# A two-block transformer forward on one core: weight splits and side sums put in another order

## The chip, the core and the metric

The kernel runs on one NeuronCore of a Trainium2 chip. Its engines run side by side and each takes its own instructions in order: TensorE (PE: matmuls; PEld: its weight loads), VectorE (DVE), ScalarE (ACT), GpSimd (POOL, here an issuer of DMAs) and SyncE (SP, the issuer of the weights' DMAs). They meet only in semaphores. The metric is the device time of one execution in microseconds.

## The reference

The reference is a forward pass of two blocks over 256 tokens of width 1024, with 256 context tokens. The first block has two layers. The change lies in its first layer: retention in four heads (forward and backward) on tokens and context, and the gated convolutional FFN behind it.

```python
def first_block(...):
    for l in range(DEPTH):
        shm, scm, gm, shf, scf, gf = ada_mod(c, ada_w[l], ada_b[l])
        cshm, cscm, cgm, cshf, cscf, cgf = ada_mod(c_ctx[None, :], ada_w[l], ada_b[l])
        ...
        if l % N_MIXERS == 0:
            yx, yc = retention_mixer(ux, uc, ret_w_in[i], ret_w_out[i], ret_decay_f[i], ret_decay_b[i], not last)
...
def retention_mixer(hx, hc, w_in, w_out, logit_f, logit_b, need_ctx):
        q, k, v, gf, gb = jnp.split(u @ w_in, [hdk, 2 * hdk, 2 * hdk + hdv, 2 * hdk + 2 * hdv], axis=-1)
...
        y = (jax.nn.silu(gf) * merge_heads(head_norm(of)) + jax.nn.silu(gb) * merge_heads(head_norm(ob)))
        return y.astype(dt) @ w_out
...
def conv_ffn(u, w_up, conv_w, conv_b, w_down):
    val, gate = jnp.split(u @ w_up, 2, axis=-1)
    return (jax.nn.silu(dwconv3(gate, conv_w, conv_b)) * val) @ w_down
```

`ada_mod` multiplies two condition vectors by a matrix of 1024 by 6144 in each layer. Most of these products aren't needed at the start; the kernel computes them on the side, during the first layer.

## The kernel before

**Three products for one.** A float32 weight is split into a high part and the rest: ScalarE copies the raw weight to `wh` (L1521), VectorE subtracts it (`wl`, L2243). TensorE multiplies high by high, high by low and low by high (`three`, L569 to L571).

**Steps and units.** A dense step is one product of 1024 by 512 for all 512 rows. It has four units (`SLOTS`), each of 24 matmuls. `raw`, `wh` and `wl` have four slots, one for each unit of a step. So slot j of the next step can be split only when TensorE has used unit j of this step, and unit 3 only when the step is over. `split(units=...)` does one or more units; the splits run one step ahead. The load of a slot of `raw` starts when VectorE has split it (`lo_done`).

**The retention's loop.** Each of the four heads h has four steps d = 4h to 4h + 3: queries and keys, values, forward gate, backward gate. Steps alternate between the lower banks of PSUM (`main`) and the upper ones (`side`). While one half takes a step, the small products of the heads use the other half. TensorE's own list (L860 to L923) puts these small products behind units: at j == 0, 1 and 2 of `dense_tokens`. The first of a step waits for `emptied`, which VectorE raises by a tiny memset (`tick`, L2262) when the last step has been read out by both engines. A step's read-out is, in turn: `rotate(h)` on VectorE (queries and keys turned by position, L2483), a copy of the values (L2579 on VectorE), `silu_gate` on ScalarE (L1710) for each gate. The small products are `turn_y` (the gated rows turned for the output projection, L850), `turn_q` (L825), `score_tiles` (L834), `attend` (L841). `gate(n, side)` on VectorE multiplies what is attended by the gate and its norm; it waits for ScalarE's squares and root (`rms_attended`), raises `gated`, and for the backward direction adds both.

**The sums on the side.** VectorE also computes the late `ada_mod` products: `sum_unit(u)` takes one piece of 128 rows of the matrix (512 KB, loaded by POOL into a ring of two, `aring`; the load of u waits until u - 2 is summed, L3286) and adds it into two rows, in two instructions (L2304; L2306 for the first piece of a row). `sum_slot(d, j)` is sum 4(d - 1) + j, four in each step 1 to 14. `add_rows` on TensorE (L783) adds the partitions up; `turn_mods` (L792) and `take_mods` bring the row to columns.

**The up projection.** Behind the output projection come 11 steps i of the FFN's up projection (`dense_features`). Read-out i (`read_ffn`, L2688 and L2695: convolution taps on VectorE, silu on ScalarE, product on VectorE) raises `emptied`. A step waits for the read-out of the step two before it, but in steps 3, 5, 7 and 8 the second unit is followed by a wait for the read-out of the step just before. In steps 1 to 6 VectorE does four more sums each, u = 56 + 4(i - 1).

The order of all this is written out by hand in each engine's list; nothing plans it.

## Time and profile before

| | us |
|---|---|
| median of 3 runs | 1898.94 (1897.3 to 1900.46) |
| the profiled execution | 1900.46 |
| its span | 1898.7 |
| TensorE busy in it | 1804.6 (95%) |
| VectorE busy | 1142.8 (60%) |
| ScalarE busy | 841.9 (44%) |
| granted TensorE clock, mean | 0.981 |

The span is the time from the first to the last instruction. Busy times say how much an engine works, not who is waited for. The retention's steps lie between 60 and 504 us of the span, the output projection up to 605, the up projection's steps 1 to 7 between 634 and 791. TensorE's busy time is modelled, since its matmuls overlap: a matmul of 512 columns is shown with 0.39 us and starts 0.23 us behind the one before it.

### The profile page before, as it was taken

Reading aid. Unit: us, or ns where it says so; the run is one execution under the profiler, and the core shown is the slowest. Engines: PE = TensorE matmul, PEld = TensorE weight load, DVE = VectorE, ACT = ScalarE, POOL = GpSimd, SP = SyncE. Lnnn points to the kernel's source line nnn. Section 1 sums busy time; section 2 is a strip of 40 time slices with the busy share of each in tenths; the row PEclk is TensorE's granted clock in tenths of the full one; section 3 lists DMA queues with packets and bytes.
Section 4 is the critical chain, followed back from the end, with each engine's and each line's share of the span. In section 5 each row is a group of like instructions: output and inputs, shape, how many; then the busy total and the mean of one; then the engine's idle time right before and its main releaser. Section 6 shows DMA issues by size and latency. Waiting matters only on the chain.

```text
span 1898.7 us, 26235 instructions
## 1 busy us (share of the span) xinstructions
PE 1804.6 (95%) x9865; PEld 1505.9 (79%) x9865; DVE 1142.8 (60%) x1523; ACT 841.9 (44%) x1211; POOL 86.9 (5%) x164
## 2 busy tenths in 40 slices
PE   5999999999999999999989998899989988989997
PEld 3877767778688888888878886899889966779986
DVE  2766757666367688544356554666655674765554
ACT  3334243342456423233255554565555545554453
POOL 3000101101000111000000000000010000000000
PEclk8999999999999999999999998899999998999999
DMA  8644544545265466333213221455554443545662
GB/s 294 197 150 132 171 149 148 158 130 171 73 242 177 142 212 187 117 86 111 99 43 129 85 90 55 155 178 177 199 166 152 155 146 100 186 135 177 182 194 100
DMA packets 150910, 282.38 MB, mean 149 GB/s; under 512 B 12652, under 2 KB 78308, under 8 KB 150689
## 3 DMA queue, kind: packets, MB, share of 16 engines
q1 hardware_dynamic: 133344, 220.54, 36.3%
q0 software_dynamic: 17472, 60.57, 10.3%
q8 instruction: 63, 1.03, 0.2%
q14 instruction: 31, 0.25, 0.0%
HBM read 276.83 MB, written 4.23 MB: 148 GB/s over the span
## 4 chain that ended last, share of the span: by engine, by line
PE 83%; DVE 8%; ACT 5%; DMA 2%; issue 2%; POOL 0%; SPq 0%; ACTq 0%; DVEq 0%; POOLq 0%
PE ps L569 24%; PE ps L570 23%; PE ps L571 23%; PE ps L841 4%; DVE wl L2243 2%; PE ps L834 1%; ACT wh L1521 1%; DMA arena<-in_norm_g 1%; PE ps L705 1%; PE ps L1126 1%; DMA raw<-in_ada_w 1%; PE ps L1107 1%; PE ps L783 1%; PE ps L718 0%; PE ps L614 0%
## 5 line engine op out<-in xcount | busy, mean ns | idle before, releaser
L2243 DVE TENSOR_TENSOR wl<-raw,wh 128x1024 fp32r<-128x1024 f32 (+1 forms) x388 | 454.4, 1181 | 394.0 <-ACT wh L1521 391.2
L1521 ACT ACTIVATE wh<-raw 128x1024 fp32r<-128x1024 f32 (+1 forms) x388 | 393.0, 1022 | 620.9 <-PE ps L571 600.8
L569 PE MATMUL ps<-uh,wh 128*128 128x256 f32 (+1 forms) x1216 | 381.7, 314 | 7.3 <-DVE spare L2265 7.3
L569 PE MATMUL ps<-wh,uh 128*128 128x512 f32 (+2 forms) x960 | 369.2, 385 | 13.2 <-issue 8.9
L570 PE MATMUL ps<-ul,wh 128*128 128x256 f32 (+1 forms) x1216 | 379.8, 312 | 0.0
L571 PE MATMUL ps<-uh,wl 128*128 128x256 f32 (+1 forms) x1216 | 379.5, 312 | 0.0
L570 PE MATMUL ps<-wl,uh 128*128 128x512 f32 (+2 forms) x960 | 355.8, 371 | 0.0
L571 PE MATMUL ps<-wh,ul 128*128 128x512 f32 (+2 forms) x960 | 355.2, 370 | 0.0
L569 PEld LDWEIGHTS ps<-uh,wh 128*128 128x128 f32 x1216 | 233.5, 192 | 22.4 <-issue 7.0
L571 PEld LDWEIGHTS ps<-uh,wl 128*128 128x128 f32 x1216 | 233.6, 192 | 12.6
L570 PEld LDWEIGHTS ps<-ul,wh 128*128 128x128 f32 x1216 | 233.5, 192 | 12.4
L569 PE MATMUL ps<-wh,ah 128*128 128x512 f32 x584 | 230.6, 395 | 4.9 <-DVE wl L2243 2.2
L569 PEld LDWEIGHTS ps<-wh,uh 128*128 128x128 f32 x960 | 183.3, 191 | 56.9 <-issue 25.9
L570 PE MATMUL ps<-wl,ah 128*128 128x512 f32 x584 | 228.3, 391 | 0.0
L571 PE MATMUL ps<-wh,al 128*128 128x512 f32 x584 | 228.2, 391 | 0.0
L570 PEld LDWEIGHTS ps<-wl,uh 128*128 128x128 f32 x960 | 183.3, 191 | 33.7 <-issue 5.3
L571 PEld LDWEIGHTS ps<-wh,ul 128*128 128x128 f32 x960 | 183.1, 191 | 31.1
L2304 DVE SCALAR_TENSOR_TENSOR arena<-arena,cvec 128x1024 f32<-128x1024 f32 x140 | 173.7, 1282 | 8.4 <-DVE res L2540 0.5
L569 PEld LDWEIGHTS ps<-wh,ah 128*128 128x128 f32 x584 | 110.3, 189 | 31.0 <-issue 7.3
L571 PEld LDWEIGHTS ps<-wh,al 128*128 128x128 f32 x584 | 110.2, 189 | 23.3
L570 PEld LDWEIGHTS ps<-wl,ah 128*128 128x128 f32 x584 | 110.4, 189 | 22.8 <-issue 0.5
L841 PE MATMUL ps<-res,arena 128*128 128x512 f32 x160 | 72.5, 600 | 3.0 <-DVE res L2540 2.1
(301 smaller groups left out, 1500.8 us busy)
## 6 DMA issues: line engine op xcount, KB each, us to landing
raw<-in_ffn_w_up SPq DMA_DIRECT2D x176, 256.0 KB
arena<-in_ada_w POOLq DMA_DIRECT2D x80, 512.0 KB, 4.1
raw<-in_w_in SPq DMA_DIRECT2D x60, 512.0 KB
raw<-in_ret_w_in SPq DMA_DIRECT2D x48, 512.0 KB
raw<-in_ffn_w_down SPq DMA_DIRECT2D x40, 512.0 KB
raw<-in_ret_w_out SPq DMA_DIRECT2D x32, 512.0 KB
raw<-in_w_up SPq DMA_DIRECT2D x32, 512.0 KB
raw<-in_w_down SPq DMA_DIRECT2D x32, 512.0 KB
```

Of the source, the lines that this page charges most:

```text
L569: pe.matmul(o, lh, rh, start=first, stop=False)
L570: pe.matmul(o, lh, rl, start=False, stop=False)
L571: return pe.matmul(o, ll, rh, start=False, stop=last)
L705: pe.matmul(o, ident[:, :], ident[:, :], start=True, stop=True)
L783: mm = pe.matmul(ps[32 * x:32 * x + 32, half + 3, 0:256], select[:, c, :], sums[q][:, c, x * 256:(x + 1) * 256], start=c == 0, stop=c == 1)
L834: mm = pe.matmul(o, qkt[:, 2 + f, k * P:(k + 1) * P], qkt[:, f, 0:n], start=f == 0, stop=f == 1)
L841: mm = pe.matmul(ps[:, half + t % 2, :], v0[:, c:c + P], vres[:, k, :], start=n == 0, stop=n == len(reads[t]) - 1)
L1107: mm = pe.matmul(ps[:, b + c, :], dqt[r, h, t * P:(t + 1) * P], dkt[r, h, :], start=True, stop=True)
L1126: mm = pe.matmul(ps[:, heads_v + h, t * P:(t + 1) * P], dpt[:, h, k, t * P:(t + 1) * P], dvs[i % 2][:, k, h * P:(h + 1) * P], start=k == 0 ...
L1521: T.mark(act.activation(wh[:, j, 0:size], raw[:, j, 0:size], ACT.Copy), hi_done)
L2243: T.mark(vec.tensor_tensor(wl[:, j, 0:size], raw[:, j, 0:size], wh[:, j, 0:size], ALU.subtract), lo_done)
L2304: ins = vec.scalar_tensor_tensor(out=o, in0=w, scalar=c32[:, k, c:c + 1], in1=o, op0=ALU.mult, op1=ALU.add)
```

## The change

The order of calls changes on three engines; no instruction's work changes.

- TensorE: the y turn of the first pair (`turn_y(0, ...)`) goes to the banks `side` instead of `side + 2`. It now waits for both backward gates (`gated` 4h) at its place, behind the third unit; the same wait ahead of the next step is gone.
- ScalarE and VectorE: the split of unit 3 for the next step stands ahead of the read-out of the step that ended, and no longer behind it.
- VectorE: the sums are one behind each split instead of partly in pairs. So the fourth one of a step stands behind split 3, and ahead of the read-out. In the up projection the same holds for steps 1 to 6, and in steps 3 and 5 three sums stand behind split 2.

```diff
@@ tensor
                         elif j == 2:
-                            turn_y(0, side + 2)
+                            pe.wait_ge(gated, 4 * h)
+                            turn_y(0, side)
                 if h:
                     y_taken(2 * h - 1)
-                    pe.wait_ge(gated, 4 * h)
@@ scalar
-            split(units=range(0, 3))
             for h in range(RH):
                 if h:
                     silu_gate(sgb)
-                    split(units=range(3, 4))
                     split(units=range(0, 1))
...
-                    take_y(2 * h - 2, side + 2)
+                    take_y(2 * h - 2, side)
+                    split(units=range(3, 4))
+                else:
+                    split()
                 hb = step_full()
                 T.mark(act.activation(qk[:, 2:4, :], ps[:, hb + 2:hb + 4, :], ACT.Copy), act_evac)
-                split(units=range(3, 4))
...
+                split(units=range(3, 4))
                 hb = step_full()
                 T.mark(act.activation(vres[:, 0:2, :], ps[:, hb:hb + 2, :], ACT.Copy), act_evac)
-                split(units=range(3, 4))
-                split(units=range(0, 3))
+                split()
                 silu_gate(sgf)
-                split(units=range(3, 4))
...
+                ahead(range(3, 4))
             silu_gate(sgb)
-            split_rows(0, 0, range(3, 4))
@@ vector
                     split(units=range(0, 1))
                     sum_slot(d, 0)
+                    gate(4 * h - 2, side)
+                    split(units=range(1, 2))
                     sum_slot(d, 1)
-                    gate(4 * h - 2, side)
+                    gate(4 * h - 1, side)
+                    split(units=range(2, 3))
                     sum_slot(d, 2)
-                    split(units=range(1, 2))
+                    take_y(2 * h - 2, side)
+                    split(units=range(3, 4))
                     sum_slot(d, 3)
-                    gate(4 * h - 1, side)
-                    take_y(2 * h - 2, side + 2)
-                    split(units=range(2, 3))
+                else:
+                    split()
                 rotate(h)
-                split(units=range(3, 4))
...
+                split(units=range(3, 4))
                 sum_slot(d + 1, 3)
                 hb = step_full()
                 T.mark(vec.tensor_copy(vres[:, 2:4, :], ps[:, hb + 2:hb + 4, :]), vec_own)
                 close()
-                split(units=range(3, 4))
...
+                split(units=range(3, 4))
                 sum_slot(d + 2, 3)
                 step_full()
                 close()
-                split(units=range(3, 4))
...
+                sum_slot(d + 3, 2)
+                ahead(range(3, 4))
+                sum_slot(d + 3, 3)
             step_full()
             close()
@@ vector, up projection
-                    if i < 7 and i not in (3, 5):
+                    if i in (3, 5, 7):
+                        split(units=range(1, 3))
+                        take_mods(6 + i // 2, main)
+                        if i < 7:
+                            sum_unit(u)
+                            sum_unit(u + 1)
+                    else:
                         sum_unit(u)
-                    split(units=range(1, 2))
...
                     if i < 7:
                         sum_unit(u + 2)
+                    split(units=range(3, 4))
+                    if i < 7:
                         sum_unit(u + 3)
-                    split(units=range(3, 4))
```

VectorE at the end of step 4h, ahead of the rotation (L2490 and on), for heads 1 to 3. L2540 is the end of a backward gate, L2481 the y read-out, L2243 a split, L2304 a sum:

```order
 L2540 TENSOR_TENSOR res<-res,arena 128x1024
+L2243 TENSOR_TENSOR wl<-raw,wh 128x1024
+L2304 SCALAR_TENSOR_TENSOR arena<-arena,cvec 128x1024 x2
 L2481 COPY arena<-ps 128x2x256
 L2243 TENSOR_TENSOR wl<-raw,wh 128x1024
+L2304 SCALAR_TENSOR_TENSOR arena<-arena,cvec 128x1024 x2
 L2490 TENSOR_TENSOR arena<-ps,arena 128x512
 L2494 TENSOR_TENSOR arena<-ps,arena 128x4x64 x2
```

The split and the sum between the y read-out and the rotation are those of unit 3 and of `sum_slot(d, 3)`.

VectorE at the end of a value step, ahead of the copy of the values (L2579 before, L2577 in the changed kernel) and the memset for `emptied` (L2265):

```order
+L2304 SCALAR_TENSOR_TENSOR arena<-arena,cvec 128x1024 x2
+L2243 TENSOR_TENSOR wl<-raw,wh 128x1024
+L2304 SCALAR_TENSOR_TENSOR arena<-arena,cvec 128x1024 x2
+L2577 COPY res<-ps 128x1024
+L2265 MEMSET spare 1x1
 L2243 TENSOR_TENSOR wl<-raw,wh 128x1024
```

The last split ahead of the copy is unit 3's, which stood behind the memset before.

VectorE in the up projection, steps 3 and 4 of the changed kernel (L2321 is `take_mods`, L2689 and L2696 the read-out):

```order
L2243 TENSOR_TENSOR wl<-raw,wh 128x1024 x3
L2321 TENSOR_TENSOR mcol<-ps,bcol 128x2x8
L2306 TENSOR_SCALAR arena<-arena,cvec 128x1024 x2
L2304 SCALAR_TENSOR_TENSOR arena<-arena,cvec 128x1024 x4
L2243 TENSOR_TENSOR wl<-raw,wh 128x1024
L2304 SCALAR_TENSOR_TENSOR arena<-arena,cvec 128x1024 x2
L2689 SCALAR_TENSOR_TENSOR arena<-ps,fcol,arena 128x2x255 x4
```

Before, the first sum of this step stood ahead of `take_mods`, and the split just ahead of the read-out:

```order
L2243 TENSOR_TENSOR wl<-raw,wh 128x1024 x2
L2306 TENSOR_SCALAR arena<-arena,cvec 128x1024 x2
L2304 SCALAR_TENSOR_TENSOR arena<-arena,cvec 128x1024 x2
L2243 TENSOR_TENSOR wl<-raw,wh 128x1024
L2321 TENSOR_TENSOR mcol<-ps,bcol 128x2x8
L2304 SCALAR_TENSOR_TENSOR arena<-arena,cvec 128x1024 x4
L2243 TENSOR_TENSOR wl<-raw,wh 128x1024
L2688 SCALAR_TENSOR_TENSOR arena<-ps,fcol,arena 128x2x255 x4
```

Two sums and a split moved: one sum row now stands between the last split and the read-out.

## Rows read from the trace of the kernel before

Times are in microseconds from the start of the span. `arena` holds most buffers, `res` the gate products, `spare` the memset's target.

**Rows 1.** Page: TensorE busy us, share of the span, instructions.
```profile
PE 1804.6 (95%) x9865; PEld 1505.9 (79%) x9865; DVE 1142.8 (60%) x1523; ACT 841.9 (44%) x1211; POOL 86.9 (5%) x164
```

**Rows 2.** Waits of PE, 60 to 830: engine, line, releaser: total us, times, longest.
```profile
PE ps L841 <- DVE res L2540: 2.1, 4, 0.5
```

**Rows 3.** PE in order of time: start us, us, line, operation, operands, count.
```profile
188.83 1.03 PE L850 MATMUL ps<-ident,res 128*128 128x128 f32 x8
...
214.98 1.67 PE L834 MATMUL ps<-arena 128*128 128x256 f32 x7
...
242.09 1.07 PE L783 MATMUL ps<-arena,pick 128*32 128x256 f32 x16
...
733.39 1.07 PE L783 MATMUL ps<-arena,pick 128*32 128x256 f32 x16
```

**Rows 4.** ScalarE in order of time, two ends of steps (brackets: idle before, releaser).
```profile
236.80 1.28 ACT L1710 ACT_TABLE_LOAD   x1 [4.36 <-PE ps L571]
...
722.68 1.06 ACT L1521 ACTIVATE wh<-raw 128x1024 fp32r<-128x1024 f32 x1 [4.38 <-PE ps L571]
```

**Rows 5.** VectorE in order of time, head 1: rotation and value read-out.
```profile
187.83 0.06 DVE L2265 MEMSET spare<- 1x1 f32 x1
...
211.15 0.06 DVE L2265 MEMSET spare<- 1x1 f32 x1
211.80 1.23 DVE L2243 TENSOR_TENSOR wl<-raw,wh 128x1024 fp32r<-128x1024 f32 x1 [0.59 <-ACT wh L1521]
213.13 2.48 DVE L2304 SCALAR_TENSOR_TENSOR arena<-arena,cvec 128x1024 f32<-128x1024 f32 x2
```

**Rows 6.** ScalarE, VectorE and PE in order of time, end of head 3.
```profile
507.83 0.41 ACT L1583 ACTIVATE ah<-arena 128x256 fp32r<-128x256 f32 x1
...
507.21 0.06 DVE L2265 MEMSET spare<- 1x1 f32 x1 [6.32 <-ACT arena L1710]
...
507.33 0.70 PE L841 MATMUL ps<-res,arena 128*128 128x512 f32 x1 [0.87 <-DVE spare L2265]
```

**Rows 7.** ScalarE, VectorE and PE in order of time, second backward gate of head 0.
```profile
173.19 0.29 ACT L1690 ACTIVATE st<-st,epsc 128x2 f32<-128x2 f32 x1
...
175.40 0.16 DVE L2532 RECIPROCAL st<-st 128x2 f32<-128x2 f32 x1
177.03 1.22 DVE L2540 TENSOR_TENSOR res<-res,arena 128x1024 f32<-128x1024 f32 x1
...
177.04 1.03 PE L850 MATMUL ps<-ident,res 128*128 128x128 f32 x8
```

**Rows 8.** VectorE in order of time, up projection.
```profile
669.06 2.48 DVE L2304 SCALAR_TENSOR_TENSOR arena<-arena,cvec 128x1024 f32<-128x1024 f32 x2
...
677.36 2.48 DVE L2304 SCALAR_TENSOR_TENSOR arena<-arena,cvec 128x1024 f32<-128x1024 f32 x2 [0.46 <-DVE arena L2304]
...
697.54 0.17 DVE L2321 TENSOR_TENSOR mcol<-ps,bcol 128x16 f32<-128x16 f32 x1
...
704.05 2.85 DVE L2688 SCALAR_TENSOR_TENSOR arena<-ps,fcol,arena 128x510 f32<-128x510 f32 x4
...
708.02 1.22 DVE L2695 TENSOR_TENSOR arena<-arena,ps 128x1024 f32<-128x1024 f32 x1 [1.13 <-ACT arena L1857]
```

**Rows 9.** Windows of 10 us: length, PE busy, granted clock, DMA share, GB/s.
```profile
1176.50:1186.50 10.00, 8.35 (x27) 0.66 0.00 0
...
1149.13:1159.13 10.00, 10.00 (x37) 0.83 0.26 84
1564.45:1574.45 10.00, 9.21 (x40) 0.83 0.28 90
1644.98:1654.98 10.00, 10.00 (x44) 1.00 0.70 230
```

**Rows 10.** PE in order of time, with the idle time before.
```profile
1176.50 1.09 PE L1135 MATMUL ps<-ident,arena 128*128 128x128 f32 x4 [4.26 <-DVE arena L2844]
...
1644.98 0.47 PE L569 MATMUL ps<-wh,ah 128*128 128x512 f32 x1 [2.24 <-DVE wl L2243]
```

More of the change, by code:

```diff
@@ L2541, in gate @@
                                              sgb[:, 2 * pair:2 * pair + 2, :], ALU.add), gated)
-            split(units=range(0, 3))
             for h in range(RH):
-                def ahead(units):
-                    split(units=units) if h < RH - 1 else split_rows(0, 0, units)
                 d = 4 * h
@@ L2568, in _ @@
                 sum_slot(d + 1, 0)
-                sum_slot(d + 1, 1)
+                split(units=range(1, 2))
                 take_qkt(2 * h, main)
-                split(units=range(1, 2))
                 if h:
                     take_mods(2 * h - 1, main)
+                sum_slot(d + 1, 1)
+                split(units=range(2, 3))
+                take_qkt(2 * h + 1, main)
                 sum_slot(d + 1, 2)
-                take_qkt(2 * h + 1, main)
-                split(units=range(2, 3))
+                split(units=range(3, 4))
                 sum_slot(d + 1, 3)
@@ L2587, in _ @@
                 decay((2,), side)
+                split(units=range(1, 2))
                 sum_slot(d + 2, 1)
-                split(units=range(1, 2))
                 vec.wait_ge(scored, 2 * h + 2)
                 decay((3,), side)
+                split(units=range(2, 3))
                 sum_slot(d + 2, 2)
-                split(units=range(2, 3))
+                split(units=range(3, 4))
                 sum_slot(d + 2, 3)
@@ L2596, in _, with ahead @@
                 close()
-                split(units=range(3, 4))
+                def ahead(units):
+                    split(units=units) if h < RH - 1 else split_rows(0, 0, units)
                 ahead(range(0, 1))
                 sum_slot(d + 3, 0)
-                sum_slot(d + 3, 1)
                 gate(4 * h, main)
-                sum_slot(d + 3, 2)
                 ahead(range(1, 2))
                 take_mods(2 * h, main)
-                sum_slot(d + 3, 3)
+                sum_slot(d + 3, 1)
                 gate(4 * h + 1, main)
                 ahead(range(2, 3))
+                sum_slot(d + 3, 2)
+                ahead(range(3, 4))
+                sum_slot(d + 3, 3)
             step_full()
             close()
-            split_rows(0, 0, range(3, 4))
             split_rows(0, 1, range(0, 1))
```

16 lines of the change are left out of this document (5 added, 11 removed).

## The prediction

> **What bounds the kernel now.** I read the page's busy shares, then the waits of TensorE in the stretch that the change touches (60 to 830 us), then each engine in order of time there. TensorE is busy 1804.6 of 1898.7 us [rows 1]. In that stretch the four waits for a gate's end are 2.1 us together [rows 2], and the rest is of that size. So the stretch has no idle time worth winning, and the question is only whether the new order makes TensorE wait. TensorE runs units of 24 matmuls; behind the first unit of a step stands its first small product, behind a wait on `emptied` (all read-out of the step before is done). These products start at 188.83, 214.98 and 242.09, without a wait [rows 3]. The VectorE memsets that release them run at 187.83 and 211.15 [rows 5]. How long a signal takes shows where TensorE does wait for it: memset at 507.21, product at 507.33, so 0.12 us [rows 6]. Slack at the head rotation is 188.83 - 187.83 - 0.12 = 0.88 us; at the value read-out 214.98 - 211.15 - 0.12 = 3.71 us.
>
> **The common delay.** The splits and weight sums are the same in number as before. What changes is who stands first when a step ends. Unit 3's split can't start earlier than the step's end, since it reuses the slot that the last unit read. Before, the read-out went first; now ScalarE's high part, VectorE's low part and then one `sum_slot` do. VectorE runs in order, so a read-out behind them is late by 1.06 (ScalarE, [rows 4]) + 0.03 (signal) + 1.23 (low part, [rows 5]) + 0.10 + 2.48 (one sum of two instructions, [rows 5]) + 0.10 = 5.0 us. The two hops of 0.10 are the gap between the low part's end, 213.03, and the sum's start, 213.13. In the old order VectorE was idle at these moments, so nothing hides the 5.0 us but the slack.
>
> **Part by part.**
> - Rotation, heads 1 to 3: late by 5.0 us, slack 0.88, so TensorE waits 4.12 us each, 12.4 us. Head 0 has no sum there, only a split: 5.0 - 2.58 = 2.42, less 0.88, 1.5 us. Behind the waiting product stand the turn of y, the next unit and all that follows, and ScalarE and VectorE wait for these in turn: the delay is kept.
> - Value read-out, all four heads: 5.0 - 3.71 = 1.29 us each, 5.2 us.
> - The forward gate's read-out (silu): here ScalarE is the long side. The old chain starts at 236.80 [rows 4]. The silu is now 1.06 us later but VectorE's memset comes only after its sum, at 236.80 + 5.0 = 241.8; TensorE asks for it at 242.09 - 0.12 = 241.97 [rows 3]. Slack 0.15, so nothing, and 0.2 each if I am a little off; the backward gate's silu ends the same kind of step in the same way. Seven such places: 0 taken, 1.5 at the most.
> - Head 3's end: there TensorE already waits for the silu, since its next unit is half as long [rows 6]. The split of one weight unit and one activation unit now goes first: 1.06 + 0.41, less some 0.2 of overlap, 1.3 us.
> - The `gated` wait moved ahead of the y turn: it asks for the second backward gate at 177.04; before, that gate ended at 177.03 + 1.22 = 178.25. Unchanged in time, this would cost 1.3 us, three times. But one sum less stands ahead of it. It can start once ScalarE's root is there, 173.19 + 0.29 = 173.48, and takes 178.25 - 175.40 = 2.85 us, so it ends at 176.4 [rows 7]. Cost nothing; the cover is 0.7 us. The removal of the same wait from the start of the next step gains nothing: it was met at 178.25, a unit (10.7 / 2, some 5.4 us) ahead of that start. Both y turns now use the same banks, which asks no more than these waits.
> - The first block's up projection, steps 1 to 6: the product's read-out now stands behind split 3 and a sum, and in steps 3 and 5 the first sums wait for split 2. In step 3 VectorE does sum 64 (1.42 us long, first of its row) behind the small addition that ends at 697.71, so until 699.2, then sum 65; then it must wait for the operand of sum 66. The ring has two slots, so this load starts when sum 64 ends. How long it takes shows where one was late: a sum ended at 669.06 + 2.48, the one two further started at 677.36, 5.8 us [rows 8]. The nearest other figure is a load of about 4.8 us, if that wait was an unlucky one. From 705.0 (or 704.0): sum, split, sum 6.1; read-out 5.2 (704.05 to 708.02 + 1.22); then four pairs of split and sum at 1.23 + 2.48, 14.9; then the next read-out 5.2. That is 736.4 (or 735.4), and if each later sum waits for its operand too, 738.0. TensorE wants it at 733.39 [rows 3]. So 2.1 to 4.6, I take 3.0 us, near the middle, as the row is one of several loads; and again at step 7: 6.0 us. Step 2, whose read-out is wanted at step 3's second unit: done 5.0 + 5.2 = 10.2 us behind the step's end, wanted 733.39 - 722.68 = 10.7 us behind it [rows 3, 4], so nothing.
>
> **The clock.** All of this stretch runs at the higher clock. Later in the program TensorE is idle six times for 3.59 to 5.04 us (one of 4.26 is shown, [rows 10]); in the 10 us behind each the granted clock was 0.66 to 0.83 (both ends shown, [rows 9]): 1.2 GHz for a part of them, and 10 x (1 - clock) = 1.7 to 3.4 us lost, 2.6 in the mean of the six. After 2.33 to 2.77 us (four, one shown) it was 0.83 to 0.85, 1.6 us lost. After 2.24 us and less it stayed at 1.00 [rows 9, 10]. The rotation's waits leave TensorE idle for some 4.0 us: 3 times 2.6, 7.8 us, between 0 and 10.2. The two in the up projection leave some 2.9 us: 3.2 us, or nothing if they are 2.1. The value read-out's 1.1 and head 3's 2.1 cost nothing more.
>
> The Trainium skill (TensorE: Matmul & The Clock Gate, section "HAM oscillation — how this bites in real kernels") says that gaps in TensorE's work make the gate fall back to half rate, and that the time lost is half of the time so spent. By that rule the sum is the one below, and without it it would be 11.0 us less. By that rule, the trace agrees: rows 9 show 0.66 over 10 us, which is 6.8 us at half rate and 3.4 lost.
>
> **Sum.** 12.4 + 1.5 + 5.2 + 1.3 + 6.0 + 7.8 + 3.2 = 37.4 us. The profiled execution took 1900.46 us (its span 1898.7 and 1.8 around it), so 1937.9. The median of the runs shown is 1898.94, so the forecast is 1936 us, 2.0% slower.
>
> **Rivals.**
> 1. The waits come but the clock doesn't fall. For it: in this stretch everything around the gap is dense work, unlike the places of rows 9. Against it: all ten idles of 2.33 us or more behind 60 us had a fall behind them. Time: 37.4 - 11.0 = 26.4, 1925 us.
> 2. More waits than I count: seven silu places at 0.2, three y turns at 1.2 (if the sum before the gate is held up by its load), the up projection at 4.6 each. 37.4 + 1.4 + 3.6 + 3.2 = 45.6, 1944.5 us. For it: slacks of 0.15 and 0.7 are thin. Against it: the sums now come one to a unit of 5.4 us, so their loads have more time than before.
> 3. Not slower: the delay is absorbed later. This needs a later wait that runs on its own time, such as the weights' DMA; TensorE would then find them ready and wait less, and 1899 us stays. The point that decides is whether some stream runs ahead of TensorE by more than the delay. Against it: each slot's load starts only when VectorE has split the slot, and that waits for TensorE, so all streams shift with it. For it: only that the gate products' load at the end of the block is long. If even the waits of rows 2 went, 2.1 us would be won; nothing in the new order removes them, since they hang on ScalarE's squares and root.
> 4. The order does not bind: the read-out would be done by an engine that has time to spare (VectorE is idle 3.7 us ahead of the rotation). But that idle time lies before the step's end and can't be used, since both the split and the sum's place are behind it. This too would give 1899 us.
>
> **How the numbers follow.** Forecast with clock falls 0.65, rival 1 0.2, rival 2 0.1, rivals 3 and 4 together 0.05. The likeliest's own range, from the clock's 1.7 to 3.4 each and the up projection's 2.1 (no fall) to 4.6, is 1928 to 1942: 26.4 - 1.8 (two times 0.9 less) + 5.1 = 29.7 at the low end, 26.4 + 3.2 + 10.2 + 3.2 = 43 at the high one. The range to hold 8 in 10 reaches down to rival 1 with its low ends and up to rival 2: 1920 to 1945. Below 0.2% (3.8 us, about what a measurement of this kernel can tell from none) on either side: faster 0.02, same 0.03, slower 0.95.
>
> **What the changed profile would show.** TensorE's waits gain a group on the VectorE memset of `emptied`: three of about 4.0 us ahead of the y turn, one of about 1.4 at head 0, four of about 1.1 us ahead of the scores, and one on the memset at head 3's end of 2.1 instead of 0.87; two of about 2.9 us ahead of the small products of `add_rows` in the up projection. The granted clock is under 1.00 in windows right behind the three long ones. The VectorE rows between a step's end and its read-out are split, sum, then read-out, with no gap. I am wrong if the sum stands behind the read-out in time, if the memset-to-product slack at the rotation was larger than 0.88, or if later waits shrink by what these add.

## The result and the profile after

| | us |
|---|---|
| changed kernel, median of 4 runs | 1932.49 (1931.06 to 1933.24) |
| kernel before, 4 runs beside it | 1898.47 (1897.3 to 1900.46) |
| ratio, 95% interval | 1.0171 (1.0158 to 1.0183) |
| profiled execution of the changed kernel | 1935.22, span 1933.4 |
| granted TensorE clock, mean | 0.976 (before 0.981) |

The change makes the kernel 1.7% slower. The two profiled executions differ by 1935.22 - 1900.46 = 34.8 us. The page's first part of the changed kernel, in the columns of [rows 1]:

```profile
PE 1814.3 (94%) x9865; PEld 1509.4 (78%) x9865; DVE 1143.3 (59%) x1523; ACT 844.0 (44%) x1211; POOL 86.9 (4%) x164
```

The counts of instructions are those of before. TensorE's busy time grew by 9.7 us, although it runs the same matmuls: the same work at a lower clock. The rest is idle time. The waits of TensorE from 60 to 870 us (line, releaser: total us, times, longest), to be held against [rows 2]:

```profile
PE ps L850 <- DVE spare L2265: 11.7, 3, 3.9
PE ps L783 <- DVE arena L2696: 5.3, 2, 3.9
PE ps L834 <- DVE spare L2265: 4.2, 4, 1.1
PE ps L841 <- DVE spare L2265: 2.3, 1, 2.3
...
PE ps L841 <- DVE res L2540: 2.1, 4, 0.6
PE ps L569 <- DVE spare L2265: 1.3, 1, 1.3
```

Only the last but one was there before with that size. The others are, from the top: the rotation of heads 1 to 3, the up projection, the value read-out of all four heads, head 3's end (0.87 of it old, [rows 6]), and the rotation of head 0. VectorE at the rotation of head 1, in order of time (start, us, line, operation; brackets: idle before and its releaser):

```profile
188.21 1.23 DVE L2243 TENSOR_TENSOR wl<-raw,wh 128x1024 fp32r<-128x1024 f32 x1 [1.94 <-ACT wh L1521]
189.54 2.48 DVE L2304 SCALAR_TENSOR_TENSOR arena<-arena,cvec 128x1024 f32<-128x1024 f32 x2
192.05 0.69 DVE L2490 TENSOR_TENSOR arena<-ps,arena 128x512 f32<-128x512 f32 x1
...
196.12 0.06 DVE L2265 MEMSET spare<- 1x1 f32 x1
```

and ScalarE and TensorE there:

```profile
187.12 1.06 ACT L1521 ACTIVATE wh<-raw 128x1024 fp32r<-128x1024 f32 x1 [4.80 <-PE ps L571]
...
196.34 1.09 PE L850 MATMUL ps<-ident,res 128*128 128x128 f32 x8 [3.88 <-DVE spare L2265]
```

ScalarE's high part starts when the step's last matmul has been read, VectorE's low part follows it, then the sum, then the rotation, with no gap. From 187.12 to 192.05 that is 4.93 us in which nothing of the read-out happens. TensorE stands still for 3.88 us of it. Windows of 10 us behind the long waits (length, PE, PEld, DVE, ACT and POOL busy, then granted clock, DMA share and GB/s):

```profile
196.00:206.00 10.00, 9.66 (x53) 7.14 (x54) 3.39 (x6) 1.19 (x3) 0.53 (x1) 0.83 0.38 118
320.00:330.00 10.00, 9.27 (x50) 6.93 (x51) 3.77 (x7) 0.98 (x2) 0.53 (x1) 0.83 0.43 129
445.00:455.00 10.00, 9.89 (x48) 7.23 (x49) 3.31 (x5) 0.98 (x2) 0.53 (x1) 0.74 0.37 111
643.00:653.00 10.00, 9.65 (x67) 9.42 (x68) 5.59 (x10) 4.87 (x11) 0.00 (x0) 0.83 0.01 2
765.00:775.00 10.00, 10.00 (x45) 7.29 (x46) 2.19 (x2) 1.34 (x3) 0.00 (x0) 0.70 0.33 105
815.00:825.00 10.00, 10.00 (x56) 8.01 (x49) 3.01 (x4) 1.51 (x3) 0.00 (x0) 1.00 0.37 108
```

The first three are the rotation, the fourth is a place between the output and the up projection, the last two are the up projection's two waits. A window at 0.83 has 1.7 us lost, 10 x (1 - 0.83).

The account, each term from the lines above (the clock's from the windows):

| place | forecast, us | profile after, us |
|---|---|---|
| rotation, heads 1 to 3 | 12.4 | 3 x 3.88 = 11.6 |
| rotation, head 0 | 1.5 | 1.3 |
| value read-out | 5.2 | 4.2 |
| head 3's end | 1.3 | 2.3 - 0.87 = 1.4 |
| up projection | 6.0 | 5.3 |
| clock at the rotation | 7.8 | 1.7 + 1.7 + 2.6 = 6.0 |
| clock in the up projection | 3.2 | 3.0 |
| clock at 643 us | - | 1.7 |
| sum | 37.4 | 34.5 |

The sum lies next to the 34.8 between the two profiled executions, but partly by luck. The same matmul, one behind an idle time of 5 us, in before and in after:

```profile
985.17 0.55 PE L569 MATMUL ps<-wh,uh 128*128 128x512 f32 x1 [5.04 <-issue]
...
1021.00 0.77 PE L569 MATMUL ps<-wh,uh 128*128 128x512 f32 x1 [5.03 <-issue]
```

Up to there the change has cost 1021.00 - 985.17 = 35.8 us, 1.3 more than the table has. About 1 us comes back behind it, where the order is the same but the clock falls at other places (one later matmul stands at 1705.08 in before and at 1739.82 in after, 34.7 us apart). The median of after is 1932.49 and its profiled execution, the slowest, 1935.22, so by the medians the loss is 34.0 us.

### The profile page after: what moved, and what is told of

Its sections match the earlier page's. It is cut to its first block, busy times and chain, and to the rows that moved or that the text cites. A ratio compares the mean times of both kernels' runs of the same rounds, so it can differ in the third digit from the quotient of the medians.

```text
span 1933.4 us, 26228 instructions
## 1 busy us (share of the span) xinstructions
PE 1814.3 (94%) x9865; PEld 1509.4 (78%) x9865; DVE 1143.3 (59%) x1523; ACT 844.0 (44%) x1211; POOL 86.9 (4%) x164
## 4 chain that ended last, share of the span: by engine, by line
PE 76%; DVE 12%; ACT 6%; DMA 3%; issue 3%; POOL 0%; DVEq 0%; ACTq 0%; SPq 0%; POOLq 0%
PE ps L569 22%; PE ps L571 21%; PE ps L570 21%; PE ps L841 4%; DVE wl L2243 3%; DVE arena L2304 2%; ACT wh L1521 1%; PE ps L834 1%; DMA raw<-in_ada_w 1%; DMA arena<-in_norm_g 1%; PE ps L1126 1%; DMA arena<-in_ada_w 1%; PE ps L705 1%; PE ps L1107 1%; PE ps L783 1%
## 5 line engine op out<-in xcount | busy, mean ns | idle before, releaser
L2243 DVE TENSOR_TENSOR wl<-raw,wh 128x1024 fp32r<-128x1024 f32 (+1 forms) x388 | 454.4, 1181 | 464.9 <-ACT wh L1521 462.5
L569 PE MATMUL ps<-wh,uh 128*128 128x512 f32 (+2 forms) x960 | 369.9, 385 | 16.1 <-issue 8.8
L2304 DVE SCALAR_TENSOR_TENSOR arena<-arena,cvec 128x1024 f32<-128x1024 f32 x140 | 173.6, 1281 | 14.7 <-DMA arena<-in_ada_w 7.7
L841 PE MATMUL ps<-res,arena 128*128 128x512 f32 x160 | 72.8, 602 | 4.4 <-DVE spare L2265 2.3
```

Of the source, the lines that this page charges most:

```text
L569: pe.matmul(o, lh, rh, start=first, stop=False)
L841: mm = pe.matmul(ps[:, half + t % 2, :], v0[:, c:c + P], vres[:, k, :], start=n == 0, stop=n == len(reads[t]) - 1)
L2243: T.mark(vec.tensor_tensor(wl[:, j, 0:size], raw[:, j, 0:size], wh[:, j, 0:size], ALU.subtract), lo_done)
L2304: ins = vec.scalar_tensor_tensor(out=o, in0=w, scalar=c32[:, k, c:c + 1], in1=o, op0=ALU.mult, op1=ALU.add)
```

## The experiments

In all of them "after" is the changed kernel and "before" the one it was made from. Each group of runs had its own runs of before beside it, so differences against before are the firmest, and those between two changed kernels are taken between ratios or between profiled executions. A profile is of one execution; medians are of 4 to 11, so the two needn't agree to a microsecond. Where a part's worth is read from profiles, it is read between the same two matmuls. The theory, A in nearly all: TensorE waits at the places named, for the read-outs that are late by a split and a sum, and the falls of its clock come from these waits and cost some 11 us more. The rivals: the clock has nothing to do with them, or other moved sums carry the loss.

### Rotation, undone in the changed kernel

```diff
@@ ScalarE, heads 1 to 3; head 0: split() -> split(units=range(0, 3))
                     take_y(2 * h - 2, side)
-                    split(units=range(3, 4))
                 hb = step_full()
                 T.mark(act.activation(qk[:, 2:4, :], ...
+                split(units=range(3, 4))
@@ VectorE, the same for head 0
                     take_y(2 * h - 2, side)
-                    split(units=range(3, 4))
-                    sum_slot(d, 3)
                 rotate(h)
+                split(units=range(3, 4))
+                if h:
+                    sum_slot(d, 3)
```

> The changed kernel with the old order at the rotation alone: ScalarE and VectorE evacuate first, then split unit 3, then sum. Theory A (the read-out behind the split and the sum is what TensorE waits for, and the idle then costs clock): the three waits of 3.88 us (4.0 us of time each), the 1.3 of head 0 and the three falls of the clock behind them (3.4, 3.15 and 5.1 us at half rate, 5.8 us lost) go: 1932.5 - 12 - 1.4 - 5.8 = 1913 us. Theory B (the delay only moves, to the value read-out or the gates): at most half of that, 1923 us or more. Theory C (the falls of the clock belong to something else): 1919 us.

1920.51 us (1914.87 to 1922.54), ratio to before 1.0094 (1.0068 to 1.012). The value lies between A's 1913 and B's 1923 and nearest to C's 1919, so it decides nothing by itself, and the waits say why. TensorE, 60 to 870 us, of this kernel:

```profile
PE ps L783 <- DVE arena L2697: 5.5, 2, 3.7
PE ps L783 <- DVE arena L2304: 5.4, 3, 1.8
PE ps L834 <- DVE spare L2265: 4.2, 4, 1.1
```

The waits at L850 are gone, and with them two of the three falls of the clock at the rotation; one stands behind the first of the new waits. For there are three new ones at L783, for a sum (L2304). `add_rows` stands behind the turn of y and adds up a row whose last piece is the fourth sum. Behind the rotation that sum is too late for it by 1.8 us. So this run was a test of another order, not of the old one, which has the fourth sum ahead of the rotation. It is repeated further on with the sum in its old place.

### The sum alone behind the rotation

```diff
@@ VectorE
                     split(units=range(3, 4))
-                    sum_slot(d, 3)
                 ...
                 rotate(h)
+                if h:
+                    sum_slot(d, 3)
```

> The changed kernel with one call moved: the fourth sum of step 4h stands behind the rotation, the split of unit 3 stays ahead. Theory A: TensorE's wait at the rotation of heads 1 to 3 falls from 3.88 by 2.58 to 1.3 us, and an idle that short brings no fall of the clock: 1932.5 - 7.7 - 5.8 = 1919 us. Without the part of the clock (theory C): 1925 us. If the split is the cause and not the sum: 1932 us. Head 0 keeps its 1.3 us.

1927.45 us (1923.03 to 1931.38), ratio 1.0147 (1.0124 to 1.017). The profile has both kinds of wait:

```profile
PE ps L783 <- DVE arena L2304: 4.5, 3, 1.5
...
PE ps L850 <- DVE spare L2265: 3.9, 3, 1.3
```

The wait at the rotation fell from 3.9 to 1.3 us each, so the sum's share of it is 2.6 (one sum and its gap) and the split's is 1.3, as at head 0. That is the forecast's split of the 5.0 us into 2.58 and 2.42 less the slack. The time is 5 us less only, since the sum now holds up `add_rows`; the expectation, written when the last result wasn't known, had overlooked that too. It is therefore nearer to C's 1925 than to A's 1919. A's words on the clock hold at two heads and not at the third: there the idles of 1.30 and 1.49 us, 2.6 us apart, have a window of 0.83 behind the first (435.54 to 445.54).

### TensorE kept busy while it waits, 28 and 16 matmuls

```diff
@@ TensorE, j == 0 of the queries' step
                     if j == 0:
+                        if h:
+                            pe.wait_ge(act_evac, 4 * h + 1)
+                            keep_clock(ps[:, main + 3, 384:TOK], 28)
                         pe.wait_ge(emptied, dense + 1)
```

`keep_clock` multiplies an identity matrix by itself into a bank that ScalarE has just read out. Nobody uses the product. The first run had 28:

> The changed kernel with 28 matmuls of the identity on TensorE (0.12 us each, 3.4 us) into a PSUM bank that ScalarE has already read, ahead of the wait for the rotation, heads 1 to 3. They compute nothing; the wait itself isn't shortened. Theory A: TensorE no longer stands idle for 3.9 us, the clock stays at its higher level, and the 5.8 us lost at half rate come back: 1927 us, with the wait shown as 0.5 us or less instead of 3.88. Theory C (the clock falls for another reason, or its fall costs nothing since TensorE catches up): 1932.5 us.

1930.08 us (1928.71 to 1934.1), ratio 1.0151 (1.0132 to 1.0171). The clock was 1.00 behind the rotation, but the time didn't show it. TensorE in order of time:

```profile
191.69 6.41 PE L705 MATMUL ps<-ident 128*128 128x128 f32 x56
197.94 1.04 PE L850 MATMUL ps<-ident,res 128*128 128x128 f32 x8
```

The 28 matmuls took 6.41 us, 0.23 each (a float32 matmul is two records here), where some 0.12 was assumed. So the wanted product came late by 6.3 - 3.9 = 2.4 us at each of three places, 7.2 together, and the 6.0 us that the clock gave back were spent. With 16, which fit into the wait:

> The changed kernel with 16 identity matmuls (into a bank that nobody reads then) on TensorE in each wait at the rotation of heads 1 to 3, where the run with 28 took 6.4 us for them and so made the product 2.1 us late. At the 0.23 us each that they took there, 16 take 3.7 us and end inside the wait of 3.88 us. Theory A (the falls of the clock behind the three waits come from TensorE being idle, and cost 5.8 us): no fall behind the rotation, the product is not later, 1932.5 - 5.8 = 1926.7 us, 1925 to 1929. Theory B (the clock would recover without them at no cost): 1932.5 us. If the idle is 3.88 but the matmuls run longer than 3.7, about 0.1 to 0.3 us more for each head.

1925.06 us (1923.67 to 1926.94), ratio 1.0126 (1.0109 to 1.0143), where after has 1.0171 (1.0158 to 1.0183): the intervals don't meet. TensorE around the rotation of head 1, and the windows there:

```profile
192.83 3.73 PE L705 MATMUL ps<-ident 128*128 128x128 f32 x32
196.88 1.09 PE L850 MATMUL ps<-ident,res 128*128 128x128 f32 x8 [0.31 <-DVE spare L2268]
...
194.00:204.00 10.00, 9.69 (x69) 7.88 (x69) 5.88 (x11) 1.13 (x3) 0.53 (x1) 1.00 0.62 178
```

The memset comes as late as in after (3.73 + 0.31 = 4.04 us behind 192.83, against 3.88), all that differs is that TensorE works in the meantime. The clock stays at 1.00 and the kernel is (1.0171 - 1.0126) x 1899 = 8.5 us faster, by the medians 7.4, where 5.8 was expected. Not all of that is the rotation's. The product at head 3's end, behind all three rotations, starts at 533.83 in after and at 529.07 here, 4.8 us earlier; that is what the three kept clocks gave, against the 5.8. Behind it this profile has a fall that after hasn't (0.83 behind head 3's idle of 2.27) and lacks the one at 643, and the up projection costs less: its two waits are 3.9 us together and not 5.3, with 1.7 us of clock behind them and not 3.0. So the falls at the rotation come from TensorE standing still, since only that was changed, and their price is real.

### Value read-out undone, up projection undone

```diff
@@ VectorE; ScalarE's split of unit 3 moves in the same way
-                split(units=range(3, 4))
-                sum_slot(d + 1, 3)
                 hb = step_full()
                 T.mark(vec.tensor_copy(vres[:, 2:4, :], ps[:, hb + 2:hb + 4, :]), vec_own)
                 close()
+                split(units=range(3, 4))
+                sum_slot(d + 1, 3)
```

> The changed kernel with the old order at the value read-out alone (copy and memset first, then split 3, then the sum). Theory A: four waits of 1.06 us, 1.25 us of time each, go: 1932.5 - 5.0 = 1927.5 us. Theory B (the wait is made up for at the next step, where the memset is late too): 1932 us.

1926.4 us (1924.34 to 1929.77), ratio 1.0131 (1.011 to 1.0152). The group at L834 is gone from the waits and the one at L850 stands unchanged, so the four waits of 1.06 us were this part's. 1932.49 - 1926.4 = 6.1 us are more than 4.2, and than the 5.0 expected. The product at head 3's end comes 533.83 - 528.32 = 5.5 us earlier: 4.2 of waits, and the window behind the third rotation is 0.85 here (441.86 to 451.86) and 0.75 in after (445.11 to 455.11), 1.0 us less of clock. So B, a delay that only moves on, is out, and this part's own worth is some 4 to 5 us.

The other, with the block of `elif i < 8` as it was before:

```diff
@@ VectorE, steps 1 to 7 of the up projection
-                    if i in (3, 5, 7):
-                        split(units=range(1, 3))
-                        take_mods(6 + i // 2, main)
-                        ...
+                    if i < 7 and i not in (3, 5):
+                        sum_unit(u)
+                    split(units=range(1, 2))
+                    ...
```

> The changed kernel with the old order in the up projection alone. Theory A: the two waits ahead of the row sums on TensorE (3.87 and 1.44 us, 4.1 and 1.5 us of time) and the fall of the clock behind the first (6.8 us at half rate, 6.0 of them with work, 3.0 us lost) go: 1932.5 - 8.6 = 1924 us. Rival (the operand loads are the bound, and they would be late in the old order too, since the retention left them in another phase): 1928 us or more.

1927.36 us (1926.25 to 1929.52), ratio 1.0152 (1.0136 to 1.0167). Both waits at L783 are gone and the rotation's 11.7 us stand. By the medians 5.1 us came back, where 8.6 had been expected; that is nearer to the rival's 1928 than to A's 1924, but the rival's mechanism is out, since in the old order no load makes TensorE wait. The profiled executions differ by 7.6. Between the same two matmuls, 642.99 to 1021.00 in after and 645.06 to 1013.32 here, this run is 9.8 us shorter: the 8.3 of waits and clock in the table, and 1.7 for the fall at 643, which this profile hasn't, are 10.0. Ahead of them it lost 2.1 us, 1.7 by a fall behind head 3's idle of 2.27 us, which after hasn't. So the part's price in the profile of after is shown; in the other executions it is smaller, as far as the medians tell.

### The up projection alone, put into the kernel before

```diff
@@ kernel before, the same block the other way
-                    if i < 7 and i not in (3, 5):
-                        sum_unit(u)
-                    ...
+                    if i in (3, 5, 7):
+                        split(units=range(1, 3))
+                        take_mods(6 + i // 2, main)
+                        if i < 7:
+                            sum_unit(u)
+                            sum_unit(u + 1)
+                    ...
```

> The kernel before with the new order in the up projection alone. Theory A: 1898.5 + 8.6 = 1907 us if the same two waits and one fall come; between 1904 (two waits of 1.5 and 4.1 without a fall) and 1909 us (both long, with a fall each).

1902.99 us (1901.04 to 1905.98, 10 runs), ratio 1.0024 (1.0014 to 1.0033), 4.1 us above the 1898.86 beside it. The two waits are 1.89 and 1.37 us here (3.3 together) and the clock doesn't fall behind them. So the same order costs some 4 us in one kernel (3.3 of waits, 2.7 to 6.3 by the interval) and 5.3 + 3.0 in the profile of after. What differs is how long a load takes. VectorE and the loads' issues on POOL, of after:

```profile
727.20 0.53 POOL L3290 DMA_DIRECT2D arena<-in_ada_w  x1 [15.66 <-DVE arena L2306]
...
732.25 2.48 DVE L2304 SCALAR_TENSOR_TENSOR arena<-arena,cvec 128x1024 f32<-128x1024 f32 x2 [2.75 <-DMA arena<-in_ada_w]
...
747.80 0.53 POOL L3290 DMA_DIRECT2D arena<-in_ada_w  x1 [8.39 <-DVE arena L2304]
...
753.50 2.48 DVE L2304 SCALAR_TENSOR_TENSOR arena<-arena,cvec 128x1024 f32<-128x1024 f32 x2 [1.25 <-DMA arena<-in_ada_w]
...
763.70 1.22 DVE L2696 TENSOR_TENSOR arena<-arena,ps 128x1024 f32<-128x1024 f32 x1 [1.12 <-ACT arena L1857]
...
764.98 1.94 PE L783 MATMUL ps<-arena,pick 128*32 128x256 f32 x16 [3.87 <-DVE arena L2696]
```

and of this experiment:

```profile
698.98 0.53 POOL L3289 DMA_DIRECT2D arena<-in_ada_w  x1 [15.72 <-DVE arena L2306]
...
702.93 2.48 DVE L2304 SCALAR_TENSOR_TENSOR arena<-arena,cvec 128x1024 f32<-128x1024 f32 x2 [1.66 <-DMA arena<-in_ada_w]
...
727.02 2.48 DVE L2304 SCALAR_TENSOR_TENSOR arena<-arena,cvec 128x1024 f32<-128x1024 f32 x2 [0.35 <-DMA arena<-in_ada_w]
```

The load of the first sum waited for took 732.25 - 727.20 = 5.05 us from issue in after and 702.93 - 698.98 = 3.95 here. VectorE's two waits for data are 2.75 + 1.25 = 4.0 us in after and 1.66 + 0.35 = 2.01 here. That is the difference of 1.98 between the waits of TensorE, 3.87 and 1.89, to a hundredth. In the second wait of after the load took 782.89 - 778.86 = 4.03 us, no other was late, and TensorE waited 1.44.

### The turn of y alone, put into the kernel before

```diff
@@ TensorE, j == 2 of the backward gate's step; VectorE and ScalarE read bank `side`
                         elif j == 2:
-                            turn_y(0, side + 2)
+                            pe.wait_ge(gated, 4 * h)
+                            turn_y(0, side)
                 if h:
                     y_taken(2 * h - 1)
-                    pe.wait_ge(gated, 4 * h)
```

> The kernel before with TensorE's part of the change alone: the y turn waits for both backward gates and writes to the other banks, VectorE and ScalarE keep the old order (they only read the other banks). The prediction said that this wait costs nothing in the new order since one sum less stands ahead of the gate, and 1.3 us each without that. Theory A: three waits of 1.2 us ahead of the y turn, 1898.5 + 4.0 = 1902.5 us. Rival (the gate is in time anyway): 1898.5 us.

1902.2 us (1899.52 to 1906.31, 11 runs), ratio 1.0016 (1.0007 to 1.0026). In the old order of sums this wait costs 1.12, 0.78 and 0.80 us, 2.7 together. First of three, on TensorE:

```profile
179.61 1.09 PE L850 MATMUL ps<-ident,res 128*128 128x128 f32 x8 [1.12 <-DVE res L2540]
```

In after the same product stands at 180.51 without a wait. So the prediction's nothing for this edit rests on the sum that was moved away from ahead of the gate, and that cover is shown by its lack here. The profiled execution, 1906.3, is one of the two slowest; it has a window of 0.83 behind an idle of 1.60 us at 621.14, the place of the fall at 643 in after, though almost nothing of the change is in this kernel.

### The rotation undone with the old place of the sum, and all three parts undone

```diff
@@ VectorE (ScalarE as in the first experiment)
                     take_y(2 * h - 2, side)
-                    split(units=range(3, 4))
                     sum_slot(d, 3)
                 else:
-                    split()
+                    split(units=range(0, 3))
                 rotate(h)
+                split(units=range(3, 4))
```

> The changed kernel with its rotation order undone, and this time with the fourth sum ahead of the rotation, as it was before (u_rot had it behind, which made the next step's small addition wait). Theory A (the order at the rotation costs the waits and the clock that the changed kernel's profile shows there: 3 x 3.88 idle, less some 0.1 each that stays, 1.3 at head 0, and 5.8 us of clock): 1932.5 - 11.6 - 1.3 - 5.8 = 1913.8 us, 1911 to 1917, and no wait at the small addition in the d steps. Theory B (this part costs only its waits, the falls of the clock are not caused by them): 1919.6 us, with falls of the clock still in this stretch. Theory C (the 1920.5 us of u_rot was the true worth of this part, not the misplaced sum): 1920.5 us, with waits of some 1.8 us still at the small addition.

1917.0 us (1911.73 to 1920.36), ratio 1.0084 (1.0058 to 1.011). The waits at `add_rows` in the heads are gone, so C is out. The profiled run took 1915.66, and its stretch of 60 to 870 us has not one fall of the clock: B is out as well. The median, 1917.0, is 3.2 us above the 1913.8 expected, at the end of A's range, and the profiled run 1.9; a group of the waits names the latter:

```profile
PE ps L850 <- DVE spare L2265: 2.2, 3, 0.7
```

With two sums and the taking of y all in the last unit, VectorE begins the rotation late by some 1.6 us, 0.7 more than the slack. Read between the same matmuls, the forecast for this part holds: the product at head 3's end comes 533.83 - 517.75 = 16.1 us earlier than in after, against 18.7 expected less these 2.2. The other 3.5 of the 19.6 us between the profiled runs come behind it and aren't waits of the rotation: no fall at the 643 of after, and a smaller loss in the up projection (waits of 2.04 and 2.06 us without a fall). With the value read-out and the up projection undone too:

> The changed kernel with the orders at the rotation, at the value read-out and in the up projection undone together. What stays of the change is the turn of y behind the gate, the order at the silu and the sums spread over the units, and head 3's end. Theory A (the three parts carry nearly all of the loss, and add up): 1899 + 1.4 (head 3's end, idle 2.26 against 0.87) = 1900.3 us, to 1903 if the turn of y costs its 1.1 three times as in o_turn. Theory B (the rest of the moved sums costs something that no wait of the profile names): 1906 us or more.

1909.41 us (1904.24 to 1910.39), ratio 1.0047 (1.003 to 1.0064). The profiled run is the fastest of the four, 1904.24, and its waits explain it: 3 x 0.7 at the rotation and 1.4 at head 3's end are 3.6 of the 3.8 us above the profiled run of before. The other three runs are 4.5 to 6.2 us above that. No profile was taken of them, so it stays open what they spend; a granted clock of 0.979 to 0.981 in them, against 0.981, gives at the most 1905 x 0.002 = 3.8 us. Theory A's 1900.3 to 1903 was missed, B's 1906 fits the median and not the profile. So the three parts don't carry all of the loss: by this run 9.7 us of the 34.0 are left when they are undone (5.7 to 12.2 by the interval), at least 2.2 of them a wait that the rest of the new order makes when the rotation's is removed.

### The rotation alone, put into the kernel before

```diff
@@ VectorE; ScalarE's split of unit 3 moves ahead of its copy
                     split(units=range(1, 2))
-                    sum_slot(d, 3)
                     gate(4 * h - 1, side)
                     take_y(2 * h - 2, side + 2)
                     split(units=range(2, 3))
+                split(units=range(3, 4))
+                if h:
+                    sum_slot(d, 3)
                 rotate(h)
-                split(units=range(3, 4))
```

> The kernel before with the rotation part alone: the fourth unit's split and one sum stand ahead of the rotation's read-out, at head 0 the split alone. Theory A (sum put forward, with the sizes that the changed kernel's profile shows): 1899 + 3 x 3.9 + 1.3 + 5.8 of clock = 1917.8 us, 1915 to 1920. Theory B (only the waits): 1912 us, no fall of the clock behind idles of 3.9 us. Theory C (this part alone would be absorbed, since the other streams don't shift with it): under 1908 us.

1919.45 us (1917.46 to 1921.74), ratio 1.0102 (1.0085 to 1.0119). Against the 1899.74 beside it this part alone costs 19.7 us, more than half of the whole loss. Its waits and windows:

```profile
PE ps L850 <- DVE spare L2265: 11.7, 3, 3.9
...
PE ps L569 <- DVE spare L2265: 1.3, 1, 1.3
...
194.00:204.00 10.00, 9.32 (x45) 6.73 (x46) 6.21 (x9) 0.98 (x2) 1.06 (x2) 0.69 0.43 131
318.00:328.00 10.00, 9.34 (x50) 6.72 (x51) 6.19 (x9) 0.98 (x2) 1.06 (x2) 0.83 0.46 135
441.00:451.00 10.00, 9.24 (x49) 6.51 (x50) 6.28 (x9) 0.98 (x2) 1.06 (x2) 0.83 0.46 133
```

11.7 + 1.3 of waits and 3.1 + 1.7 + 1.7 = 6.5 of clock are 19.5 us. The wait at the rotation is as in after to a tenth, so it doesn't depend on the rest of the change. The product at head 3's end starts at 527.03 here and at 507.33 in before, 19.7 us later, so the sum holds in the trace too. (Of these, 17.0 are left in the whole profiled execution, 1917.46 against 1900.46; the rest comes back behind it.) A's range of 1915 to 1920 was met; B's 1912 and C's under 1908 are out.

### A version that beats both: tables loaded early

The one group of [rows 2] is a read-out that waits for the gate, and the gate for ScalarE's root. In before the root's table load stands in that chain. ScalarE and the product that waits, of before:

```profile
164.11 0.20 ACT L1687 ACTIVATION_READ_ACCUMULATOR junk<-ps 128x1 f32 x1
164.32 1.28 ACT L1690 ACT_TABLE_LOAD   x1
165.62 0.30 ACT L1690 ACTIVATE st<-st,epsc 128x2 f32<-128x2 f32 x1
...
168.87 2.84 PE L841 MATMUL ps<-res,arena 128*128 128x512 f32 x6 [0.52 <-DVE res L2540]
```

```diff
@@ ScalarE, kernel before; warm(f) is an activation of one element with f
+                    warm(ACT.Sqrt)
                     rms_attended(4 * h - 2, side)
...
+            warm(ACT.Silu)
             silu_gate(sgb)
             split_rows(0, 0, range(3, 4))
             split_rows(0, 1, range(0, 1))
+            warm(ACT.Sqrt)
             rms_attended(4 * RH - 2, side)
```

> The kernel before with ScalarE's table loads made early: a root of one column ahead of the wait for each backward attention, and a silu of one column ahead of the last backward gate, both where ScalarE is idle for 4 us. The waits of TensorE that are left in the retention (four of 0.52 us for a gate, one of 0.87 for the last silu) stand behind such a load of 1.28 us. If the loads are on that chain, all five waits go: 1898.5 - 3.2 = 1895.3 us. If the squares load their own table again behind it, nothing: 1898.5 us.

1895.57 us (1893.49 to 1898.58, 11 runs), ratio to before 0.9982 (0.9973 to 0.9991). The load now runs while ScalarE waits for TensorE's products:

```profile
158.58 1.28 ACT L1710 ACT_TABLE_LOAD   x1
159.87 0.20 ACT L1710 ACTIVATE st<-epsc 128x1 f32<-128x1 f32 x1
163.45 0.60 ACT L1687 ACTIVATE junk<-ps 128x512 bf16<-128x512 f32 x1 [3.38 <-PE ps L841]
...
164.90 0.29 ACT L1690 ACTIVATE st<-st,epsc 128x2 f32<-128x2 f32 x1
```

All waits of L841 are gone, 2.1 + 0.87 = 3.0 us, and 3.3 is measured (1.7 to 5.1 by the interval), 0.2% of the kernel. At the four gates a table load of 1.28 us was worth no more than the 0.5 us by which TensorE waited. The Trainium skill (ScalarE: Activation LUTs, section "What ACT_TABLE_LOAD costs") has 1283 ns for the load, with which the trace agrees, and about 1380 ns of a drain in addition. In the rows above the load starts 0.01 us behind the end of the instruction ahead of it and the root 0.02 us behind the load's end, so no drain shows here, and the measured 1.28 us is what the switch cost.

## Why the prediction came out, point by point

- **The order at the step's end.** The wait was to be 5.0 us of delay less a slack of 0.88. Measured: 4.93 from the high part's start to the rotation's (the second gap of 0.10 is 0.03), 3.88 of wait. The sum alone is 2.6 of it and the split 1.3 (two experiments). The mechanism is shown in both directions, by the rotation part alone (19.7 us) and by its undoing. Rivals 3 and 4, an absorbed delay, are out: head 3's end comes 26.5 us later in after (533.83 against 507.33).
- **Value read-out.** 1.29 each forecast, 1.06 found. The slack was 0.2 us larger than computed.
- **The silu places.** Nothing was taken for seven of them, and none has a wait. Head 3's end is 1.4 us, as forecast.
- **The y turn.** Nothing, and in after there is none. The cover was put at 0.7 us. The gate ended at 178.66 + 1.22 = 179.88 and the product started at 180.51, so 0.6. Alone in the old order the edit costs 3.3 us by the medians, 2.7 of them as waits of TensorE; the prediction had 1.3 us three times.
- **The up projection.** Two waits of 3.0 us each were put down; they are 3.87 and 1.44. The mechanism (a load into a ring of two that sets when the sums run) is right, the size of each is not, and can't be known ahead: it goes with the load's time from issue, 3.95 to 5.05 us in the rows above, and 747.80 to 753.50 is 5.70. The prediction's two figures were 5.8 and 4.8. The step that is loose is "again at step 7": one size for two waits.
- **The clock.** Three falls at the rotation were priced 2.6 us each, from places with idles of 3.59 to 5.04 us; they cost 1.7, 1.7 and 2.6. This is the largest miss of a term, 1.8 of 7.8 us. In the experiment with the rotation alone it was 3.1, 1.7 and 1.7. So the same wait costs one of several sizes, and a mean of them is all that can be foretold. That each of the three has a fall was right, but isn't a rule: at 1599.06 in after TensorE had been idle for 3.81 us and the 10 us behind it are at 1.00, where before had 0.83 at the same place (1564.45 in [rows 9]). In the up projection one fall of 3.0 us stands for the two of 1.6. Rival 1, no fall, is out: with TensorE busy in the wait the three windows are at 1.00 and the product behind the last of them comes 4.8 us earlier.
- **What the prediction said of small idles** was that none of 2.24 us and less has a fall behind it. That step failed. At 642.99 in after TensorE was idle for 1.82 us and the window behind it has 0.83; before, 1.81 us at that place had none. This is a term that the sum lacks, 1.7 us, and it isn't the change's doing: the runs with the y turn alone and with the early table loads, both made from before, have 0.83 behind 1.60 and 1.67 us at this place. Head 3's idle of 2.26 us has no fall behind it in after, and its like has one in four of the experiments. So behind idles of this size (1.6 to 2.3 us) a fall can be neither counted on nor ruled out.
- **Other waits that the sum lacks.** None in after. But that the fourth sum is asked for by `add_rows` was nowhere in the prediction, and made two experiments test something else than meant.

The forecast was 1936 and the result 1932.5. That they are so near is in part the cancelling of misses: of the 37.4 us, 26.4 - 23.8 = 2.6 of idle time and 11.0 - 9.0 = 2.0 of the clock didn't come, and 1.7 is the fall that wasn't counted: 34.5. And what is left when the rotation, the value read-out and the up projection are undone, 9.7 us by the medians, is only in part explained.

## What to carry to other kernels

At the end of a step, what stands first on the read-out's engine is on the path of the next product, and work moved there costs its full length less the slack, even when that engine is idle a moment before. The slack can be read off two rows, the releasing memset and the product, and was right within 0.3 us at every place. Add to each long new wait of TensorE what the clock takes behind it, here 1.5 to 3.1 us for a wait of 3.9.

## What the runs showed of the hardware

- TensorE's clock fell to 1.2 GHz (from 2.4) behind idles of 3.9 us at every rotation, for 1.5 to 3.1 us of loss. Behind idles of 1.3 to 2.3 us it varied: at the same place, 1.81 us without (before) and 1.82 us with a fall (after), and in one profile, with the rotation undone at first, three idles of 1.8 us at `add_rows` with 0.83 behind the first and 1.00 behind the other two. Even an idle of 3.81 us, at 1599.06 in after, had none. The Trainium skill (TensorE: Matmul & The Clock Gate, section "HAM oscillation — how this bites in real kernels") takes the loss as half of the throttled time; by that the 0.70 over 10 us behind the up projection's wait is 6.0 us throttled and 3.0 lost. The trace agrees: with the rotation part alone the product at head 3's end comes 19.7 us late, 13.0 of them are waits, and the windows so reckoned give 6.5 of the 6.7 left.
- Sixteen float32 matmuls of 128 by 128 by 128, into a bank that nobody reads, kept the clock up through a wait of 3.9 us, at a cost of under 0.2 us (4.04 against 3.88). Each takes 0.23 us, in two records.
- A load of 512 KB issued by POOL took 3.95 to 5.70 us from issue to the use of its data, where VectorE was waiting for it. The Trainium skill (DMA: Bandwidth & Descriptors, section "Anatomy of one DMA — SWDGE (gpsimd) path") has a fixed 2.0 us and the bytes at 436 GB/s, an estimate of 3.2 us for this size. The runs are 0.7 to 2.5 us above it, beside a queue of weight loads; the measurement decides, and with it TensorE's wait.
